# Down products taken group by group over all 22 chunks, and a last norm with one value per token

### What does this kernel compute?

```python
def rmsnorm(x, g):
    return x * lax.rsqrt(jnp.mean(x * x, axis=-1, keepdims=True) + RMS_EPS) * g

def swiglu(h, w1, w3, w2):
    return (jax.nn.silu(h @ w1) * (h @ w3)) @ w2        # 1024 -> 2816 -> 1024

# per layer
x += 0.5 * swiglu(rmsnorm(x, norm_ffn1), ffn1_w1, ffn1_w3, ffn1_w2)
...                                                     # delta net and attention mixer
x += 0.5 * swiglu(rmsnorm(x, norm_ffn2), ffn2_w1, ffn2_w3, ffn2_w2)
x += sigmoid(rmsnorm(x, norm_ple) @ w_ple_gate) * (p[i] @ w_ple)
# after both layers
y = rmsnorm(x, norm_final)
```

### Which lines change?

1. The down products take both halves of G for one output group, then the next group; `down_blocks` lays the weights out in that order. Each group's result is taken out of PSUM after its second block, so one in every two blocks, and VectorE forms the low parts of G chunks 10 to 21 in one run ahead of the down blocks.
2. In the plain blocks the negated copy of the second result (`up_v`) goes from VectorE to ScalarE (`plain_v`), ahead of that block's Silu.
3. In the FFNs with one plain block VectorE forms the low part of block 1's last weights (`up_low(.., 1, 2)`) before it takes block 0 out of PSUM, and forms the sums for block 2 before the product that makes G.
4. In the first FFN of layer 0 both engines split the weights of block 2 before the norm's root and reciprocal, as the first FFN of layer 1 did already.
5. In the last norm the sums of squares are taken one per token on the partitions (X's squares as weights, one column of ones moving), Sqrt and reciprocal act on 128 x 6 values, and six products with the identity spread the result over all partitions into PSUM, from where the last multiplies read it. The squares of chunks 6 and 7 go into these products directly and are not added on VectorE, the running sum is added to later, and a Sqrt on one column stands ahead of the last square.

The diff (two semaphore declarations left out):

```diff
@@ -839,23 +839,23 @@
                     for p in range(2):
                         up_block(L, nb, ub, hid, 2 * i + p, p)
                 low = x * KF
-
-                def eleventh(k):
-                    if k == GE:
-                        pe.wait_ge(gv_done, low + GE + 1)
-
-                for q in range(2):
-                    for hf in range(2):
-                        for j in range(4):
-                            split_ready(L, nb + KF + 8 * q + 4 * hf + j)
-                            if hf == 0:
-                                pe.wait_ge(evac, L * NE + FREE + ub + (KF + j + 1 if q else KF - 1 + j // 2))
-                            if q or hf:
-                                pe.wait_ge(gv_done, low + KF)
-                            else:
-                                pe.wait_ge(gv_done, low + GE)
-                            product(j % 2, P, 11, 1, Gh, Gl, 2 * j, starts=hf == 0, stops=hf == 1, k0=11 * hf,
-                                    before=eleventh if q + hf + j == 0 else None)
+                banks = L * NE + FREE + ub + KF
+
+                def chunk(s):
+
+                    def wait(k):
+                        if s or k >= GE:
+                            pe.wait_ge(gv_done, low + 11 * s + k + 1)
+                    return wait
+
+                pe.wait_ge(gv_done, low + GE)
+                for s in range(2 * KD):
+                    m, hf = divmod(s, 2)
+                    split_ready(L, nb + KF + s)
+                    if hf == 0:
+                        pe.wait_ge(evac, banks + (m - 3 if m > 3 else m // 2 - 1))
+                    product(hf, P, 11, 1, Gh, Gl, 2 * (m % 4), starts=hf == 0, stops=hf == 1, k0=11 * hf,
+                            before=chunk(s) if s < 2 else None)
 
             def tr(out, in_, rows=P):
                 return nc.tensor.transpose(out, in_, CC[0:rows, C_ID:C_ID + rows])
@@ -1350,13 +1350,37 @@
                         last = nc.tensor.matmul(ps[:, 6 + c, 0:HT], w, x[:, k, c * HT:(c + 1) * HT],
                                                 start=k == 0 and n == 0, stop=k == KD - 1 and n == 2)
                 last.then_inc(half_product, 1)
+
+            def token_sums(x, c, start, stop):
+
+                for q in range(2):
+                    t = c * HT + q * P
+                    nc.tensor.matmul(ps[:, 4, 2 * c + q:2 * c + q + 1], x[:, t:t + P], CC[:, C_ONE:C_ONE + 1],
+                                     start=start and c + q == 0, stop=stop, skip_group_check=True)
+                t = c * HT + 2 * P
+                return nc.tensor.matmul(ps[0:HT - 2 * P, 4, 4 + c:5 + c], x[:, t:t + HT - 2 * P], CC[:, C_ONE:C_ONE + 1],
+                                        start=False, stop=stop, skip_group_check=True)
+
+            pe.wait_ge(half_ones, 1)
+            pe.wait_ge(acc_ready, DEPTH * NH + KD - 2)
             for c in range(2):
-                pe.wait_ge(half_evac2, c + 1)
-                pe.wait_ge(acc_ready, DEPTH * NH - 1)
-                nc.tensor.matmul(ps[:, 6 + c, 0:HT], ones, accu[:, c * HT:(c + 1) * HT], start=True, stop=False)
+                token_sums(accu, c, True, False)
+            pe.wait_ge(sq_ready, DEPTH * NH + KD - 1)
+            for c in range(2):
+                token_sums(ta[:, 0, :], c, False, False)
+            for c in range(2):
                 pe.wait_ge(half_sq, c + 1)
-                nc.tensor.matmul(ps[:, 6 + c, 0:HT], ones, ta[:, 1, c * HT:(c + 1) * HT], start=False, stop=True
-                                 ).then_inc(half_sum, 1)
+                token_sums(ta[:, 1, :], c, False, True).then_inc(half_sum, 1)
+            pe.wait_ge(half_rec, 1)
+            pe.wait_ge(half_evac2, 2)
+            n4 = HT - 2 * P
+            for c in range(2):
+                for q in range(2):
+                    nc.tensor.matmul(ps[:, 6 + c, q * P:(q + 1) * P], R[:, 2 * c + q:2 * c + q + 1].broadcast_to([P, P]), ident,
+                                     start=True, stop=True)
+                last = nc.tensor.matmul(ps[:, 6 + c, 2 * P:HT], R[0:n4, 4 + c:5 + c].broadcast_to([n4, P]), CC[0:n4, C_ID:C_ID + n4],
+                                        start=True, stop=True)
+            last.then_inc(half_r, 1)
 
         def split_chunk_act(act, L, nj, m, par, ready):
 
@@ -1516,7 +1540,16 @@
                 to, bank = {0: (ps[:, 4 * p + 1, 0:HT], 2), 1: (tb[:, p, A1], 3), 2: (tb[:, p, A0], 2), 4: (ps[:, 4 * p, 0:HT], 2)}[f]
                 A_(to, ps[:, 4 * p + bank, 0:HT], ACT.Copy).then_inc(up_copy, 1)
 
+            def plain_v(L, hid, n):
+
+                act.wait_ge(ta_ready, up_first(L, hid) + n + 1)
+                if n > 1:
+                    act.wait_ge(g_ready, up_first(L, hid) + n - 1)
+                A_(halves(tb[:, n % 2, :]), pair(4 * (n % 2) + 2), ACT.Copy, scale=-1.0).then_inc(evac, 1)
+
             def up_silu(L, hid, n):
+                if n < plain(L, hid):
+                    plain_v(L, hid, n)
                 act.wait_ge(ta_ready, up_first(L, hid) + n + 1)
                 A_(ta[:, n % 2, :], ta[:, n % 2, :], ACT.Silu).then_inc(silu_done, 1)
 
@@ -1552,14 +1585,15 @@
                         up_out(L, hid, n, 2)
                     if n == 0 and np == 1:
                         form_scaled(act, L, nj, hid, 3)
-                    if (n if L == 0 or hid else n > 1) or np == 1:
+                    if n > 1 or np == 1:
                         next_high(n + 1, 0)
                     if n == 0 and np == 1:
                         form_high(act, L, hid, 3)
-                    if (n if L == 0 or hid else n > 1) or np == 1:
+                    if n > 1 or np == 1:
                         next_high(n + 1, 1)
-                    if n == 0 and L and not hid:
-                        form_scaled(act, L, nj, hid, 3)
+                    if n == 0 and np > 1:
+                        if L:
+                            form_scaled(act, L, nj, hid, 3)
                         for q in range(2):
                             next_high(2, q)
                     if n == 0:
@@ -1595,8 +1629,8 @@
                         down_high(L, nb + KF + s + 2, s)
                     elif s == 14:
                         hi(L, nb + KF + 16, 0, nb // 2 + 19, cols=1024 if hid else 2048)
-                    if s % 8 > 3:
-                        m = s // 8 * 4 + s % 4
+                    if s % 2:
+                        m = s // 2
                         split_chunk_act(act, L, nj + 1, m, m % 2, x_ready(L, ub + KF + m))
                 hi(L, nb + KF + 17, 1, nb // 2 + 19, cols=1024 if hid else 2048)
                 if hid:
@@ -1905,17 +1939,14 @@
                 act.wait_ge(half_x, c + 1)
                 A_(ta[:, 1, c * HT:(c + 1) * HT], X[:, KD - 1, c * HT:(c + 1) * HT], ACT.Square).then_inc(half_sq, 1)
 
-            def root_half(c):
-                act.wait_ge(half_sum, c + 1)
-                A_(R[:, c * HT:(c + 1) * HT], ps[:, 6 + c, 0:HT], ACT.Sqrt, scale=1.0 / D, bias=eps).then_inc(half_root, 1)
-
-            act.wait_ge(acc_ready, DEPTH * NH - 2)
+            act.wait_ge(acc_ready, DEPTH * NH + KD - 2)
             gate_half(0)
             square_half(0)
             gate_half(1)
+            A_(nlam[:, 0:1], eps, ACT.Sqrt)
             square_half(1)
-            root_half(0)
-            root_half(1)
+            act.wait_ge(half_sum, 2)
+            A_(R[:, 0:6], ps[:, 4, 0:6], ACT.Sqrt, scale=1.0 / D, bias=eps).then_inc(half_root, 1)
 
 
         @block.gpsimd
@@ -2043,11 +2074,8 @@
 
             def up_v(L, hid, n):
                 v = halves(tb[:, n % 2, :])
-                if n < plain(L, hid):
-                    V.tensor_scalar(v, pair(4 * (n % 2) + 2), -1.0, None, ALU.mult).then_inc(evac, 1)
-                else:
-                    dve.wait_ge(up_copy, 4 * formed(L, hid, n) + 4)
-                    TT(v, pair(4 * (n % 2) + 2), v, ALU.add).then_inc(evac, 1)
+                dve.wait_ge(up_copy, 4 * formed(L, hid, n) + 4)
+                TT(v, pair(4 * (n % 2) + 2), v, ALU.add).then_inc(evac, 1)
 
             def up_g(L, hid, n):
                 dve.drain()
@@ -2074,23 +2102,29 @@
                 if np == 1:
                     form_sums(dve, L, hid, 3)
                 for n in range(KF):
-                    if n:
+                    if n and n == np == 1:
+                        up_low(L, nb, hid, n, 2)
+                        up_u(L, nb, hid, 0)
+                        up_sums(L, nb, hid, 2)
+                        up_g(L, hid, 0)
+                    elif n:
                         up_u(L, nb, hid, n - 1)
-                        up_v(L, hid, n - 1)
-                    if n >= np:
-                        up_low(L, nb, hid, n, 2)
-                    if n:
+                        if n > np:
+                            up_v(L, hid, n - 1)
+                        if n >= np:
+                            up_low(L, nb, hid, n, 2)
                         up_g(L, hid, n - 1)
-                    if np <= n + 1 < KF:
```

(46 more changed lines are left out.)

### What did one profiled run look like?

How to read it: one execution, slowest core, us unless ns; L and a number is a source line. 1 busy time by engine, 2 the same in 40 slices (tenths; PEclk the granted TensorE clock), 3 DMA queues, 4 the chain that set the end, 5 groups by cost and what they waited for, 6 DMA issues and landing times.

```text
span 2620.1 us, 54264 instructions
## 1 busy us (share of the span) xinstructions
PE 2579.9 (98%) x22942; PEld 2442.7 (93%) x22942; DVE 1804.8 (69%) x2386; ACT 1186.3 (45%) x1644; POOL 126.0 (5%) x62
## 2 busy tenths in 40 slices
PE   9999999999999999999999999999999999999997
PEld 8999999976699999999999999999657999999997
DVE  7987447655676799844799863658466668988446
ACT  6655224413663565532455542334236535655223
POOL 0000000331000000000000000013310000000000
PEclk9999999999999999999999999999999999999998
DMA  4223233278422233322233322322873222323221
GB/s 154 97 96 103 90 124 99 82 240 282 145 82 85 77 112 100 115 97 83 81 113 98 110 94 92 132 90 95 289 257 104 94 81 81 112 96 117 89 96 63
DMA packets 142127, 304.44 MB, mean 116 GB/s; under 512 B 14962, under 2 KB 25202, under 8 KB 141426
## 3 DMA queue, kind: packets, MB, share of 16 engines
q1 hardware_dynamic: 141938, 301.79, 34.9%
HBM read 290.30 MB, written 11.44 MB: 115 GB/s over the span
## 4 chain that ended last, share of the span: by engine, by line
PE 92%; DVE 4%; ACT 1%; DVEq 1%; issue 1%; DMA 0%; SPq 0%; ACTq 0%
PE ps L683 34%; PE ps L780 29%; PE ps L731 14%; PE ps L813 3%; PE ps L984 2%; PE ps L1076 1%; PE ps L1139 1%; PE ps L1124 1%; PE ps L861 1%; PE ps L1095 1%; PE ps L866 1%; PE ps L888 1%; PE ps L1293 1%; DVE ring L1993 1%; PE ps L1153 0%
## 5 line engine op out<-in xcount | busy, mean ns | idle before, releaser
L683 PE MATMUL ps<-Gh,ring 128*128 128x260 f32 x2816 | 454.0, 283 | 2.2 <-DVE ring L1993 2.2
L683 PEld LDWEIGHTS ps<-Gh,ring 128*128 128x128 f32 x2816 | 386.0, 188 | 3.0 <-DVE ring L1993 3.0
L731 PE MATMUL ps<-Hh,ring 128*128 128x260 f32 x2048 | 342.2, 286 | 0.1
L731 PEld LDWEIGHTS ps<-Hh,ring 128*128 128x128 f32 x2048 | 285.2, 188 | 4.4 <-issue 2.3
L683 PE MATMUL ps<-Gl,ring 128*128 128x260 f32 x1408 | 282.5, 282 | 0.0
L1465 ACT ACTIVATE ring<-raw 128x2048 fp32r<-128x2048 f32 (+1 forms) x72 | 134.4, 1866 | 227.0 <-PE ps L683 122.4
L1465 ACT ACTIVATE ring<-rawd 128x1408 fp32r<-128x1408 f32 x64 | 88.4, 1381 | 319.3 <-PE ps L683 314.5
L780 PE MATMUL ps<-HS,UHb 128*128 128x260 f32 x1248 | 228.4, 283 | 4.0 <-DVE ULb L1993 4.0
L780 PE MATMUL ps<-XR,UHa 128*128 128x260 f32 x1248 | 231.0, 282 | 0.0
L1993 DVE TENSOR_TENSOR ring<-rawd,ring 128x1408 fp32r<-128x1408 f32 x64 | 104.0, 1625 | 182.7 <-ACT ring L1465 182.7
L780 PE MATMUL ps<-HS,UHa 128*128 128x260 f32 x1248 | 228.3, 283 | 0.0
(11 more groups left out here) (354 smaller groups left out, 5428.8 us busy)
## 6 DMA issues: line engine op xcount, KB each, us to landing
wodd<-in_ffn_up SPq DMA_DIRECT2D x88, 512.0 KB, 4.8
rawd<-in_ffn_down SPq DMA_DIRECT2D x128, 352.0 KB, 3.4
weven<-in_ffn_up SPq DMA_DIRECT2D x80, 512.0 KB, 4.7
kb<-in_cache_k SPq DMA_DIRECT2D x128, 256.0 KB, 4.1
kb<-in_cache_v SPq DMA_DIRECT2D x128, 256.0 KB, 3.9
raw<-in_w_in SPq DMA_DIRECT2D x56, 512.0 KB, 4.6
raw<-in_w_gate SPq DMA_DIRECT2D x32, 512.0 KB, 4.7
raw<-in_w_ab SPq DMA_DIRECT2D x16, 512.0 KB, 4.3
```

The lines of the kernel that those rows point to most:

```text
L683: last = nc.tensor.matmul(ps[:, bank + 2 * m + c, 0:HT], w, x[:, k0 + k, c * HT:(c + 1) * HT], start=starts and k == 0 and n == 0, stop=st ...
L731: last = nc.tensor.matmul(ps[:, 2 * m + c, 0:HT], w, x[:, k, c * HT:(c + 1) * HT], start=k == 0 and t == 0, stop=k == KD - 1 and t == 2)
```

### How long did it take before?

| | before |
|---|---|
| median of 3 | 2624.42 us (2621.94 to 2625.93) |
| the profiled execution's own time | 2621.86 us |
| its span | 2620.1 us |
| mean granted TensorE clock | 0.995 |
| TensorE matmul busy | 2579.9 us (98%) |
| VectorE busy | 1804.8 us (69%) |
| ScalarE busy | 1186.3 us (45%) |
| chain that ended last | TensorE 92%, VectorE 4%, ScalarE 1% |
| data moved | 304.44 MB, mean 116 GB/s |

### What was predicted before the run?

TensorE, busy 98% of the span, bounds the kernel nearly everywhere. Tail minus 4.0 us, first FFN minus 2.1, second FFNs plus 2.0: together about 4.2 us below 2624.4 us, so 2620.2 us, between 2616.5 and 2624.0 us.

### What happened to the run time?

Change in run time: +0.28%.

The changed kernel takes 2632.03 us (median) against 2625.88 us for the kernel before, run beside it; the ratio is 1.0028, with a 95% interval of 1.0018 to 1.0038. By the ratio that is 7.4 us slower (the two medians alone lie 6.2 us apart), clear of the noise and outside the forecast range of 2616.5 to 2624.0 us. One of the nine executions of the changed kernel took 4014.07 us at a mean granted clock of 0.582, and the ratio leaves it out.

A forecast was written before the change was run, and what follows sets the result against it.

The forecast's parts named there:

- In the second FFN of each layer the forecast had TensorE's matmul 1.2 us later: Second FFNs, matmul that started at 915.75 us: about 1.2 us later; two layers plus 2.0 us, part taken back later.
- Block 2's 2.07 us wait in the first FFN would go: First FFN: low parts formed before the norm's reciprocal, so block 2's wait for them goes, minus 2.1 us.
- The down order counts zero: Down products: waits of 2.8 us in all, at most 0.5 us each; new group order frees little, counted as zero.
- The last norm gains 4.0 us: Tail after TensorE's last product: additions, table load and reciprocal save time, spreading products cost some; sum 4.0 us earlier.
- The two additions: Last norm: of two additions before the seventh chunk (1.49 us) and one more behind it, 1.9 us leaves the path.
- The reciprocal: Last norm: the reciprocal of 3.41 us shrinks to about 0.3 us.
- the load 1.28 us: Last norm: the 1.28 us table load moves under other work and gives back about 1.0 us.
- the spreading products: Last norm: six spreading products and their wait cost about 2.0 us; 4 us in the unfavourable case.

### Why was the forecast wrong?

The forecast was 4.2 us faster (its terms add up to 4.1 us), and the kernel became 7.4 us slower (ratio 1.0028, 1.0018 to 1.0038).

**The main cause.** The negated copy of a plain block's second result went to ScalarE, ahead of Silu (a plain block is one of the first up blocks of an FFN, which use no sums of blocks). With it the load of Silu's table moved from idle time into TensorE's wait. With this copy alone back on VectorE the kernel was 3.7 us faster than before (ratio 0.9986), so within the whole change the move costs 11 us (0.0042 of 2625 us); with the new orders of the up blocks undone, it still costs 5.5 us (ratio 1.0012 with it, 0.9991 without). With the copy left on ScalarE and one tiny Silu ahead of it, so that the load comes early, the kernel was as fast as before (0.9996): some 8 of the 11 us are the place of the load. The intervals of the ratios leave about 3.5 us of doubt on either side of each of these three costs, an estimate that takes the two intervals as independent.

**How 1.28 us three times become 8 us.** Every FFN loads Silu's table after the square root's. In the first FFN of layer 1 the late load costs nothing (227.61 us from its first plain block to its down products, 227.55 us before); in the three others it stands in a chain that TensorE ends up waiting for. In the profiles the stretches up to the down products are 3.2 us (first FFN of layer 0), 2.3 and 2.4 us (second FFNs) shorter with the early load than with the late one, 7.9 us in all. In each second FFN 1.4 us of this is idle time of TensorE (its wait is 4.6 and 4.7 us with the late load, 3.2 and 3.3 us with the early one) and 0.9 to 1.0 us is busy time for the same matmuls, which ran at a lower mean clock: over the 25 us around the wait the granted clock is 0.86 with the late load and 0.93 with the early one. In the first FFN the profile with the late load was 0.2 us behind at block 0's multiply by R, 1.6 us behind one block later, and still 1.6 us at 74 us; the rest of the 3.2 us came after that, where the granted clock from 70 to 80 us was 0.83 with the late load and 1.00 with the early one. The Trainium skill, page "ScalarE: Activation LUTs", section "What ACT_TABLE_LOAD costs", gives 1283 ns for a load and 1380 ns of drain beside it. The trace agrees with the first figure (1.28 us) and not with the second: the copy ends at 921.12 us, and Silu starts at 922.44 us, 1.29 us after the load began.

**Step by step.**

- *In the second FFN of each layer the forecast had TensorE's matmul 1.2 us later: the low part of block 1's last weights (ULb) is formed first, then a copy and Silu stand on ScalarE ahead of its copies for block 1.* Of this path one term was put at nothing, the load of Silu's table. Those stretches became 3.6 and 4.1 us longer, and TensorE's wait grew from 2.0 us to 4.6 and 4.7 us. With the load made early the wait was 3.2 and 3.3 us, 1.2 to 1.3 us above before, where the forecast had 1.2 us. I had placed the copy in ScalarE's queue but left the table load where the profile of before had it, at 910.41 us, in idle time. That load belongs to the next instruction that needs the table, and it moves when something that waits is put ahead of that instruction. This is the step that failed.
- *Block 2's 2.07 us wait in the first FFN would go.* It went, and nothing was won: the changed kernel waits 2.1 us before block 3 (for ULa, low parts of weights) and 1.9 us before block 5 (for HS, sums of activations). Splitting the weights earlier does not shorten the loop that VectorE and ScalarE run once per plain block. The copy lengthened it: from one block's multiply by R to the next it took 9.87 us (43.63 to 53.50 us), before 9.38 us (41.79 to 51.17 us), because copy and Silu now follow each other on ScalarE while VectorE idles 1.20 us for Silu (timeline of the changed kernel):

```profile
44.35 0.61 ACT L1489 ACTIVATE tb<-ps 128x520 f32<-128x520 f32 x1 [1.99 <-DVE ta L2024]
44.86 0.63 ACT L1489 ACTIVATE ta<-ta 128x520 f32<-128x520 f32 x1
...
45.52 0.70 DVE L2024 TENSOR_TENSOR G<-tb,ta 128x520 f32<-128x520 f32 x1 [1.20 <-ACT ta L1489]
```

With the copy alone back on VectorE both waits were gone, and from block 0's multiply by R to the down products it was 209.1 us against 211.2 us before: the forecast's 2.1 us. That profile's down products still begin at 243.70 us against 243.83 us, because it was 2.0 us behind at block 0's multiply by R; its granted clock from 10 to 20 us was 0.66, against 0.87 before.

- *The down order counts zero.* Right: from the first FFN's down products to the next stage it is 137.8 us in all five kernels that have it, against 137.9 us before. The wait for weights fell by 2.2 us and idle time without a releaser rose by 2.3 us.
- *The last norm gains 4.0 us.* It gained 1.5 us in this profile: from the last product's first matmul (2595.89 us before, 2609.83 us after) to y's multiplies it is 15.6 us before and 14.1 us after, and 13.7 to 14.7 us over the five kernels that have this norm, so the gain is 0.8 to 1.8 us. The two additions moved away as forecast, 2.0 us at the last multiply by R; the early Sqrt ahead of the last square took 0.4 us of it back. The rest gave nothing: from the end of the last square to y's multiplies it is 5.3 us before and 5.4 us after. The reciprocal saved 3.2 us and the load 1.28 us, but 1.1 us of sums stand behind the last square, which the forecast did not count, and the spreading products hold VectorE for 3.50 us at a granted clock of 0.50, where the forecast had 2.0 us. With only the down order and this norm the ratio was 0.9991 (0.9982 to 1.0001), so a gain of these two in the whole time is not shown.

**The rest of the 12.4 us between the two profiles.** The mixers, which the change does not touch, took 1.7 and 1.1 us longer in the changed kernel's profile, nearly all of it busy time of TensorE (1.6 and 1.4 us) for the same matmuls. In the profiles of the four further kernels, each the changed one with a part altered or put back, the same stretches lay between 1.2 us shorter and 1.3 us longer than before. It looks like spread between executions, though 1.7 us lies a little outside what the other profiles show.

**Left open.** ULb first and block 2's early split were undone only together. The traces tell them apart by stage: with the copy on VectorE, ULb first costs 0.7 us of wait in each second FFN (2.70 against 1.99 us), and the early split saves the 2.1 us wait in the first. No run has one without the other, and in the whole time the pair does not stand out from noise (0.9986 with both, 0.9991 without, each give or take 0.0009). Neither was the copy on ScalarE with an early load told apart from the copy on VectorE beyond noise (0.9996 and 0.9986).

### What carries over to other kernels?

Before you put an instruction into the queue of ScalarE, look for the table load in the profile and ask which activation it belongs to. Here a copy that waited, put ahead of that activation, took the load with it onto the path in three of four FFNs, and a one-column activation in idle time put it back. Moving work from a busy engine to a less busy one can lose time where both take turns on the same block: here the copy and Silu had run side by side, then ran one after the other, and each block took 0.49 us more. When a wait vanishes, follow the next blocks: the gain is real only if no later wait takes it.

### What did the runs show of the hardware?

- A table load is not held by the wait of the activation that it serves. Before, it ran from 910.41 us while Silu started only at 913.46 us, when ta was ready; with the copy ahead it began at 921.15 us, after the copy's own wait.
- The lower clock did not belong to a place in the program: a wait of 2.0 us was followed by the full clock in some places and by the lower one in others. After the 2.07 us wait that ended at 37.57 us the stretch from 45 to 50 us, and the one from 34 to 40 us, show 1.00; after the 1.99 us wait that ended at 915.75 us the stretch from 915 to 920 us shows 0.71, and the equal wait in layer 1 leaves 1.00. With only the down order and the last norm changed, the same three waits were there (2.1, 2.0 and 2.0 us), and it was the other way round: 0.80 from 40 to 45 us, 1.00 from 915 to 920 us, 0.72 from 2210 to 2215 us in layer 1. The 4.6 and 4.7 us waits of the changed kernel left 0.86 over 25 us in both layers.
- Six small products with the identity (12 matmul records, two of the products from 4 rows) took from 2620.49 to 2623.89 us at a granted clock of 0.50, as long as the reciprocal over 520 columns that they replaced (3.41 us).
